# Late expert rows split in two parts, five landing buffers, and two smaller moves in a hybrid decoder layer

## What was changed

All eight U slots of a late group go through the same rounding and subtraction as the V slots, in the same three split buffers. The activations are split once (`h2_split`). TensorE multiplies the rounded weights with both parts of the activations at once (384 columns) and the remainder weights with the rounded part (192 columns); the two halves of the result are added by ScalarE (copy) and VectorE (add) before the gelu. The landing buffers go from eight to five. Six of the 128 row operations move from the late groups to the gate-matrix stage, and one per group from the U part to the V part. The compression's two matrices are multiplied in plain fp32 from the landing slot, with no splits of it or of its input.

```diff
+RL = 5
+U_SPLIT = 8
+PLAIN = (S_W1K, S_W1K + 1, S_W1V, S_W1V + 1)
-IN_G, IN_LOADING, IN_V0, IN_LATE = 6, 2, 16, 10
-IN_LATE_U = 7
+IN_G, IN_LOADING, IN_V0, IN_LATE = 12, 2, 16, 10
+IN_LATE_U = 6
...
 # stream loads: a landing buffer comes free
-                    if i < 8:
-                        sp.wait_ge(u_done, N_EARLY + 8 * g + i + 1)
+                    if i < U_SPLIT:
+                        sp.wait_ge(split_lo, split_u(g, i) + 1)
...
 # compression, TensorE
-                        pe.matmul(out[:, 0:64], w[0], blocks_hl[:, l].rearrange("p c n -> p (c n)"), ...)
-                        last = pe.matmul(out[:, 0:32], w[1], blocks_hl[:, l, 0, :], ...)
+                        last = pe.matmul(bank[6 + kv][:, 0:32], ring_raw[:, s % R, j * P:(j + 1) * P], blocks[:, l, :],
+                                         start=(l == 0), stop=(l == CMP_LEN - 1))
...
 # late U slot, TensorE
-                    for ko in range(KO):
-                        last = pe.matmul(bank[(N_U + c) % 2][:, 0:ND], tile[:, ko * P:(ko + 1) * P], h2T[:, ko, :], ...)
+                        pe.wait_ge(split_lo, m + 1)
+                        hi, lo = split(m)
+                        for ko in range(KO):
+                            w = slice(ko * P, (ko + 1) * P)
+                            pe.matmul(b[:, 0:2 * ND], hi[:, w], h2_split[:, ko].rearrange("p c t -> p (c t)"), ...)
+                            last = pe.matmul(b[:, 0:ND], lo[:, w], h2_split[:, ko, 0, :], ...)
+                        last.then_inc(split_used, 1)
...
 # late U slot, ScalarE
+                        act.wait_ge(split_used, split_u(g, i) + 1)
+                        act.copy(cross[:, i % 2, :], bank[(N_U + i) % 2][:, ND:2 * ND]).then_inc(cross_out, 1)
...
+                    if i + RH < U_SPLIT:
+                        split_high(split_u(g, i + RH))
+                    if V_FIRST <= i < V_FIRST + 2:
+                        split_high(split_v(g, i - V_FIRST))
+                    if i < U_SPLIT:
+                        act.wait_ge(sum_out, U_SPLIT * (g - EARLY_G) + i + 1)
+                        act.activation(ga[:, i % 2, :], cross[:, i % 2, :], ACT.Gelu_apprx_tanh).then_inc(ga_ready, 1)
...
 # late U slot, VectorE
+                        dve.tensor_tensor(cross[:, i % 2, :], cross[:, i % 2, :], bank[(N_U + i) % 2][:, 0:ND],
+                                          ALU.add).then_inc(sum_out, 1)
+                    if 0 < i <= U_SPLIT:
+                        dve.wait_ge(ga_ready, U_SPLIT * (g - EARLY_G) + i)
+                        gated(ga[:, (i - 1) % 2, :], c - 1)
+                    if 1 < i <= U_SPLIT + 1:
+                        w_low(c - 2)
+                    if i + RH < U_SPLIT:
+                        split_low(split_u(g, i + RH))
+                    if V_FIRST < i <= V_FIRST + 2:
+                        split_low(split_v(g, i - V_FIRST - 1))
                     gathers(before + IN_LATE_U * (i + 1) // 8)
```

More of the change, by code:

```diff
@@ L68 @@
 RH = 3
+RL = 5
+U_SPLIT = 8
+PER_S = U_SPLIT + 8
 ND = 192
@@ L105 @@
 GELU_G = 8
-IN_G, IN_LOADING, IN_V0, IN_LATE = 6, 2, 16, 10
-IN_LATE_U = 7
+GELU_I = 6
+H2_AT = 31
+V_FIRST = 5
+IN_G, IN_LOADING, IN_V0, IN_LATE = 12, 2, 16, 10
+IN_LATE_U = 6
 class Steps:
@@ L215, in build @@
         split_b = sb("split_b", [P, 2, 2048], F32R)
+        with ExitStack() as c2:
+            accC = sb("accC", [P, D], c=c2)
         h2T = sb("h2T", [P, KO, ND])
@@ L262, in raw_slot, with split_slot, split_u, split_v @@
             k = n - 2 * N_EARLY
[L263 to L271, removed]
+            if k % RL < RV:
+                return experts[:, k % RL, :], x_part[k % RL], N_EARLY // RP + N_EARLY // RV + k // RL + 1
+            return late_raw[:], late_part, k // RL + 1
+        def split_slot(m):
+            if m < N_EARLY:
+                return N_EARLY + m
+            g, i = (m - N_EARLY) // PER_S, (m - N_EARLY) % PER_S
+            return 2 * N_EARLY + PER_G * g + (i if i < U_SPLIT else i + 8 - U_SPLIT)
+        def split_u(g, i):
+            return N_EARLY + PER_S * (g - EARLY_G) + i
+        def split_v(g, i):
+            return N_EARLY + PER_S * (g - EARLY_G) + U_SPLIT + i
+        def plain_u(g, i):
+            return N_EARLY + (8 - U_SPLIT) * (g - EARLY_G) + i - U_SPLIT
+        def split(m):
             slot = split_b[:] if m % RH == 0 else split_a[:, m % RH - 1]
@@ L358, in build @@
         w_ready = sem("w_ready")
[L359 to L362, removed]
+        late_part = sem("late_part")
+        h2_hi = sem("h2_hi")
+        h2_lo = sem("h2_lo")
+        cross_out = sem("cross_out")
+        sum_out = sem("sum_out")
+        ga_ready = sem("ga_ready")
+        split_hi = sem("split_hi")
+        split_lo = sem("split_lo")
+        split_used = sem("split_used")
         v_bank = sem("v_bank")
@@ L392, in _ @@
                 sp.dma_start(ring_raw[:, s, :], a["stream"][s]).then_inc(landed[s], 16)
[L393 to L399, removed]
+            for s in range(R, S_U0):
                 sp.wait_ge(lo_ready, s - R + 1)
+                if s - R in PLAIN:
+                    sp.wait_ge(slots_done, s - R + 1)
                 sp.dma_start(ring_raw[:, s % R, :], a["stream"][s]).then_inc(landed[s % R], 16)
@@ L561, in compress @@
             def compress(kv):
-                out = bank[6 + kv]
-                pe.wait_ge(blocks_lo, kv + 1)
+                pe.wait_ge(blocks_ready, kv + 1)
                 for half in range(2):
                     s = (S_W1K, S_W1V)[kv] + half
-                    pe.wait_ge(lo_ready, s + 1)
+                    pe.wait_ge(landed[s % R], 16 * (s // R + 1))
                     for j in range(16):
                         l = 16 * half + j
[L570 to L574, removed]
+                        last = pe.matmul(bank[6 + kv][:, 0:32], ring_raw[:, s % R, j * P:(j + 1) * P], blocks[:, l, :],
+                                         start=(l == 0), stop=(l == CMP_LEN - 1))
                     last.then_inc(slots_done, 1)
@@ L813, in _ @@
                 pe.wait_ge(w_ready, c + 1)
-                pe.wait_ge(v_lo, c + 1)
-                hi, lo = v_split(c)
+                pe.wait_ge(split_lo, c + 1)
+                hi, lo = split(c)
                 final = c == N_EARLY - 1
@@ L835, in folded, with bank_free @@
                 pe.matmul(bank[j % 2][:, :], fold[:, 0:P], accC[:, cols], start=False, stop=True).then_inc(back_ready, 1)
-            for g in range(LATE_G):
-                for i in range(8):
-                    c = N_EARLY + 8 * g + i
-                    tile, landing, count = raw_slot(2 * N_EARLY + PER_G * g + i)
-                    if c < N_EARLY + 2:
-                        pe.wait_ge(v_out, 1 + i)
-                    if c > N_EARLY:
-                        pe.wait_ge(tb_out, N_U + c - 1)
-                    pe.wait_ge(landing, 16 * count)
-                    for ko in range(KO):
-                        last = pe.matmul(bank[(N_U + c) % 2][:, 0:ND], tile[:, ko * P:(ko + 1) * P], h2T[:, ko, :],
-                                         start=(ko == 0), stop=(ko == KO - 1))
-                    last.then_inc(u_done, 1)
+            def bank_free(g, i):
+                if i < U_SPLIT:
+                    pe.wait_ge(sum_out, U_SPLIT * (g - EARLY_G) + i + 1)
+                else:
+                    pe.wait_ge(tb_out, N_U + plain_u(g, i) + 1)
@@ new lines, in _ @@
+            for g in range(EARLY_G, GROUPS_P):
+                for i in range(8):
+                    b = bank[(N_U + i) % 2]
+                    if i >= 2:
+                        bank_free(g, i - 2)
+                    elif g > EARLY_G:
+                        bank_free(g - 1, i + 6)
+                    else:
+                        pe.wait_ge(v_out, 1 + i)
+                    if i < U_SPLIT:
+                        m = split_u(g, i)
+                        if m == N_EARLY:
+                            pe.wait_ge(h2_lo, 2)
+                        pe.wait_ge(split_lo, m + 1)
+                        hi, lo = split(m)
+                        for ko in range(KO):
+                            w = slice(ko * P, (ko + 1) * P)
+                            pe.matmul(b[:, 0:2 * ND], hi[:, w], h2_split[:, ko].rearrange("p c t -> p (c t)"), start=(ko == 0),
+                                      stop=False, skip_group_check=True)
+                            last = pe.matmul(b[:, 0:ND], lo[:, w], h2_split[:, ko, 0, :], start=False, stop=(ko == KO - 1),
+                                             skip_group_check=True)
+                        last.then_inc(split_used, 1)
+                    else:
+                        tile, landing, count = raw_slot(2 * N_EARLY + PER_G * (g - EARLY_G) + i)
+                        pe.wait_ge(landing, 16 * count)
+                        for ko in range(KO):
+                            last = pe.matmul(b[:, 0:ND], tile[:, ko * P:(ko + 1) * P], h2T[:, ko, :], start=(ko == 0),
```

(102 more changed lines are left out.)

68 lines of the change are left out of this document (22 added, 46 removed).

## The computation

```python
def _compress(raw, pe, w1, w2):
    ...
    blocks = jnp.concatenate([c[:, :-1], c[:, 1:]], axis=2) + pe[:, None, :]
    hid = jax.nn.gelu(jnp.einsum('bnlgd,lde->bnge', blocks, w1))
    return jnp.einsum('bnge,ef->bgnf', hid, w2)
...
def _peer(h, w_q, sub_keys, exp_u, exp_v):
        ...
        eidx = jnp.take_along_axis(cidx, top_j, axis=-1)
        gw = jax.nn.softmax(top_v, axis=-1)
        u = exp_u[eidx]
        v = exp_v[eidx]
        a = jax.nn.gelu(jnp.einsum('td,thkd->thk', xb, u).astype(jnp.float32))
        return jnp.einsum('thk,thkd->td', (gw * a).astype(dt), v)
```

## The kernel as it stood

| what | value |
|---|---|
| median of 3 runs | 2010.87 us (2001.43 to 2015.02) |
| the profiled execution, time and span | 2009.67 us, span 2007.8 us |
| TensorE busy | 1952.4 us, 97% |
| VectorE, ScalarE busy | 1238.5 us (62%), 642.5 us (32%) |
| VectorE busy in the gate-matrix stage, 806 to 893 us | 75.51 of 87 us |
| moved by DMA in one late group, 1278 to 1357 us | 28.08 MB, mean 355 GB/s; in many slices 400 to 423 GB/s |
| TensorE idle for the first compression | 2.7 us |

### One profiled run, no edit

One profiled execution on the slowest core, in us unless ns is written; L12 is line 12 of the kernel. 1 busy time (PEld: TensorE's weight loads), 2 busy tenths in 40 slices (PEclk: granted clock), 3 DMA queues, 4 the chain that ended last, 5 costly groups with the idle time before them and its releaser, 6 DMA issues.

```text
span 2007.8 us, 27375 instructions
## 1 busy us (share of the span) xinstructions
PE 1952.4 (97%) x11300; PEld 1763.1 (88%) x11300; DVE 1238.5 (62%) x1810; ACT 642.5 (32%) x831; POOL 206.4 (10%) x216
## 2 busy tenths in 40 slices
PE   7999999999879999999999999999999999999996
PEld 7998999789779999998777989889889889899894
DVE  5444454567463496885888566476575575665656
ACT  5333455444333101223444222232131232232222
POOL 1000123000000000000323111111011011111100
PEclk9889999999889999999999999999999999999998
DMA  7454433745233765777999999898898898998961
GB/s 305 160 187 170 166 123 112 275 186 224 105 133 127 254 261 212 260 293 260 335 344 343 386 371 373 334 397 328 348 397 329 351 385 333 361 378 331 393 252 42
DMA packets 124538, 548.31 MB, mean 273 GB/s; under 512 B 58000, under 2 KB 58064, under 8 KB 60160
## 3 DMA queue, kind: packets, MB, share of 16 engines
q1 hardware_dynamic: 52928, 374.36, 48.6%
q0 software_dynamic: 20096, 147.04, 18.9%
q10 hardware_dynamic: 51392, 25.17, 4.7%
HBM read 530.74 MB, written 14.68 MB: 272 GB/s over the span
## 4 chain that ended last, share of the span: by engine, by line
PE 96%; DVE 2%; DMA 0%; ACT 0%; issue 0%; SPq 0%; POOL 0%; DVEq 0%; ACTq 0%
PE bank L847 23%; PE bank L531 16%; PE bank L775 10%; PE bank L546 10%; PE bank L806 6%; PE bank L809 6%; PE bank L807 6%; PE bank L805 6%; PE bank L808 6%; PE bank L795 2%; PE bank L571 1%; PE bank L573 1%; DVE hres L1358 1%; PE bank L629 0%; DMA ring_raw<-in_stream 0%; DVE hres L1364 0%
## 5 line engine op out<-in xcount | busy, mean ns | idle before, releaser
L1175 DVE TENSOR_TENSOR ring_lo<-ring_raw,ring_hi 128x2048 fp32r<-128x2048 f32 x96 | 219.9, 2291 | 208.1 <-ACT ring_hi L884 208.0
L531 PE MATMUL bank<-actT_hi,ring_hi 128*128 128x256 f32 x912 | 262.8, 288 | 11.7 <-DVE ring_lo L1180 9.0
L531 PE MATMUL bank<-actT_lo,ring_hi 128*128 128x256 f32 x912 | 260.2, 285 | 0.0
L531 PE MATMUL bank<-actT_hi,ring_lo 128*128 128x256 f32 x912 | 260.1, 285 | 0.0
L847 PEld LDWEIGHTS bank<-h2T,experts 128*128 128x128 f32 x1408 | 229.4, 190 | 1.5
L847 PE MATMUL bank<-h2T,experts 128*128 128x192 f32 x1408 | 230.6, 326 | 0.0
L847 PE MATMUL bank<-h2T,late_raw 128*128 128x192 f32 x1408 | 230.6, 326 | 0.0
L847 PEld LDWEIGHTS bank<-h2T,late_raw 128*128 128x128 f32 x1408 | 229.1, 190 | 0.0
L775 PE MATMUL bank<-h2T,experts 128*128 128x192 f32 x1280 | 216.3, 326 | 0.0
L884 ACT CAST ring_hi<-ring_raw 128x2048 fp32r<-128x2048 f32 x96 | 183.0, 1907 | 102.0 <-PE bank L546 90.0
L775 PEld LDWEIGHTS bank<-h2T,experts 128*128 128x128 f32 x1280 | 206.9, 190 | 0.0
(11 more groups left out here) (244 smaller groups left out, 3296.4 us busy)
## 6 DMA issues: line engine op xcount, KB each, us to landing
experts<-in_stream SPq DMA_DIRECT2D x168, 1024.0 KB, 7.3
ring_raw<-in_stream SPq DMA_DIRECT2D x96, 1024.0 KB, 4.8
late_raw<-in_stream SPq DMA_DIRECT2D x88, 1024.0 KB, 9.0
gate_matrix<-stage ACTq DMA_DIRECT2D x12, 1024.0 KB, 4.8
gbuf<-gate_matrix ACTq DMA_DIRECT2D x32, 384.0 KB, 12.0
gb<-in_ln_g POOLq DMA_DIRECT2D x3, 1024.0 KB, 6.6
gb<-in_ln_b POOLq DMA_DIRECT2D x3, 1024.0 KB, 9.5
act_raw<-in_xT SPq DMA_DIRECT2D x4, 512.0 KB, 7.0
```

The lines of the kernel that those rows point to most:

```text
L531: last = pe.matmul(bank[n % 2][:, 0:T], ring[w][:, s % R, k * P:(k + 1) * P], act[x][:, k, :], start=(k == 0 and i == 0), stop=(k == KO - ...
L1175: dve.tensor_tensor(ring_lo[:, r, :], ring_raw[:, r, :], ring_hi[:, r, :].bitcast(F32), ALU.subtract).then_inc(lo_ready, 1)
```

## Timing with the edit

New time over old: 1.0286, so slower.

The changed kernel takes 2065.49 us (median; 2061.01 to 2066.79) against 2006.29 us before (four executions; the 2010.87 us further up is of the first three): a ratio of 1.0286, 95% interval 1.0241 to 1.0332, slower by about 59 us. The profiled execution has a span of 2059.2 us. Its page: engine totals, then TensorE's busy share and granted clock in 40 slices of the span.

A forecast was written before the change was run, and what follows sets the result against it. The prediction took TensorE as the limit in late groups, with VectorE and DMA nearly binding and holding a group at about 74.5 us. It summed 2011 - 44 + 4 - 3 = 1968 us, range 1935 to 2016.

The forecast's parts named there:

- 44 us gained in the late groups: Late groups: 4 us less per group from split U products, 44 us in 11 groups.
- 15% for slower: Whole kernel: chance 0.15 of being slower by over 1%, against 0.68 faster by over 1% and 0.17 within 1%.
- The price of the products: Late U slots: a 384-column and a 192-column rounded product take 0.17 + 0.11 = 0.28 us, 4.5 us a slot.
- The feared case: Late U slots: 192-column rounded products at four cycles a column, 0.32 us instead of 0.11; kernel about 2240 us.
- I expect these to hold the group at about 74.5 us: Late groups: VectorE's load and the DMA nearly bind beside TensorE's 72.7 us, leaving 4 us less per group.
- The DMA term: Late groups: 28.08 MB per group need 67 us at 420 GB/s, through five landing buffers instead of eight.
- The gate-matrix stage, put at 4 us more: Gate-matrix stage: VectorE, busy 75.5 of 87 us, gets six more rows (13.7 us), making 89 us; adds about 4 us.
- The compression, put at 3 us less: Compression: keeps 128 instructions at the weight-load pace and loses a 2.7 us wait; 3 us less.

## Review

### Why the prediction was wrong

The forecast was 1968 us, 44 us gained in the late groups, with 15% for slower; the kernel takes 2065.49 us and is 2.9% slower. The main cause: in every late group ScalarE and VectorE wait for each other in a ring that takes 7.27 us a turn where TensorE needs 4.55 us a slot, and only the order of their instructions makes it so long. Exchanging two of ScalarE's instructions brought the kernel to 1988.44 us. Point by point:

- **The price of the products was right.** 384 columns and 192 columns in the rounded type were put at 0.28 us together; they start every 0.285 us. The feared case, four cycles a column for the 192-column product, did not occur.
- **The step that failed: "I expect these to hold the group at about 74.5 us".** It was taken from VectorE's work per group, about 68 us, set beside TensorE's 72.7 us (and from the DMA, below), as if work that fits into the time also gets done in it. The loss is not in an amount but in an order. In the changed kernel ScalarE's rounding copy of a coming U slot stands behind a small copy that waits for VectorE's gated product; VectorE's subtraction waits for the rounding copy; a row operation stands behind the subtraction and the next gated product behind that. One turn takes 0.27 (add) + 0.27 (gated product) + 0.11 (signal) + 0.26 (small copy) + 1.94 (rounding copy and signal) + 2.21 (subtraction) + 2.21 (row operation), 7.27 us, where TensorE needs 4.55. TensorE waits for the additions of this ring, and at the V slots for subtractions. That made a group 85.47 us long (VectorE's first subtraction of the V part at 1252.86 and at 1338.33 us; 83.4 to 87.5 over the late groups) instead of 74.5, and the late groups and the end 61 us longer than before (947.5 against 886.7).
- **This is shown, not argued.** Putting the rounding copy ahead of the small copy, with no work taken away, made the kernel 1988.44 us, 77 us less than changed; leaving ScalarE alone and putting VectorE's row operation ahead of its subtraction made it 2001.19 us. With the split of the U slots undone and all else kept it took 1999.59 us.
- **The rest of the gap to the forecast was the same pattern a second time.** Once per group, the rounding copy of the third V slot stood behind the last small copy; exchanging these too gave 1961.08 us, ratio to before 0.9746 (0.9711 to 0.9782), and a group of 74.6 us. That is the group that the forecast had given the changed kernel: its estimate fits the kernel with both orders put right. Only then did VectorE's load show: with two rows per group moved out of the U part as well, the kernel took 1950.06 us and a group 73.42 us, in which TensorE was busy all but 0.2% of the time.
- **What an idle TensorE cost on top.** Over 755 us of late groups TensorE idled 66 us, 7.5 us per group of 85.47 us, and its granted clock had a mean of 0.97. In the group from 1242.6 to 1328.1 us it was 0.50 for two stretches of about 3.4 us, which by an estimate from these figures cost 3.4 us. So of the 12.05 us by which this group is longer than one of the fastest kernel (73.42 us), somewhat over a quarter was slower running rather than waiting. The forecast had no term for it.
- **The DMA term, 420 GB/s as a limit with five landing buffers, bound nothing** (single slices of the old kernel's late group show up to 438 GB/s). The fastest kernel moved 371 GB/s with five buffers over its late groups and TensorE hardly waited, and with the U slots plain again but five buffers kept the group stayed at 78.51 us.
- **The gate-matrix stage, put at 4 us more, cost 1.6 us** (257.5 against 255.9 us). The forecast's own figures, VectorE busy for 89 us in a stage of 87, give 2 us.
- **The early V stage, which had no term, took 3.8 us more** (188.9 against 185.1 us). With the split of the U slots undone it was back at 185.1 us.
- **The compression, put at 3 us less, is not shown by itself.** Its products were taken at 0.11 us apart throughout. That is the pace at the start of a run only: in the old kernel's second run TensorE never idled, and yet its granted clock was 0.50 from 128 us to the end of the run at 135 us, with products 0.21 us apart. The two runs took 13.7 and 10.7 us before and take 10.0 and 10.2 us in the changed kernel, and the 2.7 us wait is gone. The stretch up to the early U products, 665.3 against 680.1 us, looks like much more; but it varied from 664.6 to 678.9 us between six kernels that are the same in it, and the granted clock explains this. By an estimate from the clock of 20-us windows, the lower clock cost 34 us of that stretch before, 21 us in the changed kernel, and between 19 and 36 us in the others; less this cost, all seven have 643 to 646 us. So most of the 15 us of this pair of executions is the luck of the clock, which the forecast had no term for.

The Trainium skill (Perfetto Trace Analysis, section "Optimization Strategy") advises finding the gaps on the engine that should be saturated and what signal ends them, and says that bubbles which repeat "can mean" too few buffers. The gaps did repeat here, several in each late group, and yet an exchange of two instructions on an engine that was 40% busy, with no buffer added, brought back more than the loss.

### What to carry to other kernels

When a change makes a pair of in-order engines feed each other several times per tile, add up the ring, not the engines: follow one tile from an instruction back to itself, counting everything that merely stands ahead in program order, and compare the turn with the time of the engine that should be the limit. On each engine issue first what only needs old data (here a rounding copy of a landed buffer) and behind it what waits for the other engine. A forecast from busy sums is at best the time of a good order, and the changed kernel may not have that order.

### What the runs showed of the hardware

- A float32r product of 192 columns shows no slow rate: a pair of 384 and 192 columns starts every 0.285 us. At the pace of the 512-column products in the same trace, 0.23 us each, 576 columns would take 0.26 us; at four times that pace for the 192 columns the pair would take about 0.5 us. The plain fp32 product of 192 columns took 0.33 us. The Trainium skill (FP8 and Floating Point Precision, section "TensorE Precision Notes") puts plain fp32 at four passes. An estimate from it, 4 x 192 columns at 2.4 GHz, is 0.32 us, and the trace agrees.
- Idle stretches of 1.68 and 2.06 us on TensorE were followed by the lower clock for about 3.4 us each (0.42 us between products of 512 columns instead of 0.23), and one of 1.38 us was not. The length alone does not decide: with two instructions of ScalarE exchanged, an idle stretch of the same 2.06 us, up to 1404.61 us, left the granted clock at 1.00. So a short wait can cost more than its own length, but need not.
- The lower clock also came without any wait: in the old kernel's second compression, a run of products of 64 and 32 columns with TensorE never idle, the granted clock was 1.00 up to 127 us and 0.50 from 128 us to the end of the run at 135 us.
- VectorE ran in the late groups at 90% busy beside a TensorE that hardly waited: a load that high is no warning by itself.
